# An eleventh 2 MB weight slot, with tokens and results accumulated in PSUM and small buffers moved

### Which function is being tuned?

```python
def moe(h, w_router, b_router, w_gate, b_gate, w_up, b_up, w_down, b_down):
    t = h.reshape(B * T, D)                                   # 288 x 1024
    logits = (t @ w_router + b_router).astype(jnp.float32)
    top_v, top_i = lax.top_k(logits, TOP_K)                   # 4 of 32
    probs = jax.nn.softmax(top_v, axis=-1)
    comb = jnp.sum(jax.nn.one_hot(top_i, N_EXPERTS) * probs[..., None], axis=1)
    y = jnp.zeros((B * T, D), jnp.float32)
    for e in range(N_EXPERTS):
        gate = jnp.minimum(t @ w_gate[e] + b_gate[e], SWIGLU_LIMIT)
        up = jnp.clip(t @ w_up[e] + b_up[e], -SWIGLU_LIMIT, SWIGLU_LIMIT)
        hid = (up + 1.0) * gate * jax.nn.sigmoid(gate * SWIGLU_ALPHA)
        y = y + comb[:, e:e + 1] * (hid @ w_down[e] + b_down[e])
    return y
# x = x + moe(rms_norm(x, g_moe), ...); y_prompt, y_sample = rms_norm(x, g_final)
```

### Which lines change?

`SLOTS` goes from 10 to 11; the new slot lies in `arena` with the two that were there at its end. To make room, the residual and the results of the 256 prompt tokens stay in four banks of PSUM (`psX`, `psY`) from the routing to the final norm, the scatter accumulates there, and VectorE adds only the tail (the 32 sample tokens). The dispatch goes to the banks of gate and up, the picks are transposed in two steps into the banks of down, and small buffers move. The core of the diff:

```diff
-SLOTS = 10
-TURN = (2, 3, 4, 5, 6, 7, 8, 9, 0, 1)
+SLOTS = 11
+TURN = (2, 3, 4, 5, 6, 7, 8, 9, 10, 0, 1)
+APART = (5, 7)
-EARLY = (6, 7)
+EARLY = (7, 8)
...
 def asked(load):
-    return load | 1 if load // 12 in WHOLE else load
+    low, high = slot_of(load & ~1), slot_of(load | 1)
+    return load | 1 if load // 12 in WHOLE and high == low + 1 and low not in APART else load
...
         SPARE = 27096 - (SLOTS - 8) * SLOT
-        y = part(arena, 8448, 2, D)
-        y_tail = arena[:, 8192:8448]
-        gf_row = ring[:, 4 * SLOT:4 * SLOT + D]
+        y_tail = const[:, 1300:1556]
+        gf_row = arena[:, SPARE:SPARE + D]
-        h_tok = part(arena, 14592, 2, D)
-        gT = part(arena, 17664, 2, TOK)
+        h_tok = part(arena, 8960, 2, D)
+        gT = (after_x[:, 2560:2560 + TOK], const[:, 256:256 + TOK])
+        psGU = ps[:, 4:6, :].rearrange("p b f -> p (b f)")
+        psY_of = (psX, psY)
...
# SyncE, experts
-                    if q in WHOLE:
+                    if asked(load_of(q, n, 0)) == load_of(q, n, 1):
-                        elif not (opening and n == 5):
+                        elif not opening:
                             wait_used(r, load - SLOTS)
-                        elif opening and n == 5:
+                        elif opening and load >= SLOTS:
                             for k in range(4):
-                                sp.wait_ge(S["used"], 4 * c + k + 1)
+                                sp.wait_ge(S["used"], 4 * (load - SLOTS) + k + 1)
...
# TensorE, before the routing
             for j in range(2):
                 for k in range(KT):
-                    last = nc.tensor.transpose((psX, psY)[j][:, k * P:(k + 1) * P], xT[:, k, j * P:(j + 1) * P], ident)
+                    last = nc.tensor.matmul(psY_of[j][:, k * P:(k + 1) * P], xT[:, k, j * P:(j + 1) * P], ident,
+                                            start=(k % 4 == 0), stop=True, skip_group_check=True)
...
# TensorE, scatter_tile
-                    out = (psY, psX)[j][:, h * 512:(h + 1) * 512]
-                    last = nc.tensor.matmul(out, gT[:, h, j * P:(j + 1) * P], ye[h], start=True, stop=not biased, skip_group_check=True)
+                    out = psY_of[j][:, h * 512:(h + 1) * 512]
+                    last = nc.tensor.matmul(out, gT[h][:, j * P:(j + 1) * P], ye[h], start=False, stop=not biased, skip_group_check=True)
...
# TensorE, step
                 multiply(psG, in_xe(1), 2, half, True)
                 pe.wait_ge(S["hid_ready"], 2 * s + 1)
-                pe.wait_ge(S["y_added"], s * PARTS + 3)
                 turn_hid(0)
-                for p in range(2):
-                    for j in range(TT):
-                        ins = nc.tensor.transpose(psY[:, p * 512 + j * P:p * 512 + (j + 1) * P],
-                                                  wpick[:, j, p, :, :].rearrange("t a c -> t (a c)"), ident)
-                ins.then_inc(S["wpickT_done"], 1)
+                pe.wait_ge(S["y_added"], s + 1)
+                turn_wpick(psD, 0)
+                multiply(psG, in_xe(1), 2, rest, True)
+                pe.wait_ge(S["hT_ready"], 2 * s + 1)
+                turn_wpick(psT, 1)
+                biases(1)
+                multiply(psU, in_xe(1), 3, range(KT), False, "up_done")
...
-                multiply(psG, in_xe(1), 2, rest, True)
-                biases(1)
-                multiply(psU, in_xe(1), 3, range(KT), False, "up_done")
-                pe.wait_ge(S["hT_ready"], 2 * s + 1)
+                pe.wait_ge(S["gT_ready"], 2 * s + 2)
                 multiply(psD, in_hT(0), 4, half, True)
...
-                    dispatch(psX)
+                    dispatch(psGU)
...
# ScalarE, after the routing, and the closing
-            for j in range(2):
-                copy(y[:, j, :], (psX, psY)[j]).then_inc(S["y_added"], 1)
...
-                act.wait_ge(S["wpickT_done"], s + 1)
-                copy(gT, psY.rearrange("p (a t) -> p a t", a=2)[:, :, 0:TOK]).then_inc(S["gT_ready"], 1)
+                for p in range(2):
+                    act.wait_ge(S["wpickT_done"], 2 * s + p + 1)
+                    copy(gT[p], (psD, psT)[p][:, 0:TOK]).then_inc(S["gT_ready"], 1)
...
-                    square(2 * j + 1, y[:, j, 0:512], sq_half[:, 2 * j:2 * j + 1])
+                    square(2 * j + 1, psY_of[j][:, 0:512], sq_half[:, 2 * j:2 * j + 1])
...
# VectorE
             def add_up(s):
                 dve.wait_ge(S["scat_done"], s * PARTS + 1)
                 nc.vector.tensor_tensor(y_tail, y_tail, psD[:, 0:256], ALU.add).then_inc(S["y_added"], 1)
-                add_tile(s, 0)
-
-            def add_tile(s, j):
-                for h in range(2):
-                    at = slice(h * 512, (h + 1) * 512)
-                    dve.wait_ge(S["scat_done"], s * PARTS + (2 * j + h + 2))
-                    nc.vector.tensor_tensor(y[:, j, at], y[:, j, at], (psY, psX)[j][:, at], ALU.add).then_inc(S["y_added"], 1)
```

More of the change, by code:

```diff
@@ L61 @@
 VECW = 86 + CT * TAPS
-CONST = dict(ones=(0, 128), ident=(128, 128), before=(256, 128), mean64=(384, 128), iota=(512, 64), istack=(576, 64),
+CONST = dict(ones=(0, 128), ident=(128, 128), before=(256, 128), mean64=(384, 128), istack=(512, 64), iota=(576, 64),
              causal=(640, 128), causal_s=(768, 128), levels=(896, 6 * 64), of_sample=(1280, 8), not_sample=(1288, 8),
@@ L171, in build @@
         SPARE = 27096 - (SLOTS - 8) * SLOT
+        misc = sb("misc", [P, 672])
         ring = sb("ring", [P, RING * SLOT])
@@ L176, in build @@
         const = sb("const", [P, CONSTW])
-        vec = sb("vec", [P, VECW])
+        vec = misc[:, 0:VECW]
         slot = [part(ring, i * SLOT, KT, 512) for i in range(RING)]
@@ L204, in build @@
         eps = sb("eps", [P, 3])
[L205 to L208, removed]
+        rs = misc[:, 210:210 + TOK]
+        PC = part(misc, 498, CT, NC - 1)
+        PCs = part(misc, 514, CT, NB)
+        shift_out = part(misc, 546, RW, 1 + NB)
         amax = const[:, 1230:1239]
@@ L250, in build @@
         b_down = arena[2 * NE:3 * NE, 13056:14080]
-        gf_tail = ring[:, 4 * SLOT + D:4 * SLOT + D + 256]
+        gf_tail = arena[:, SPARE + D:SPARE + D + 256]
         h_tail = arena[0:2 * TAIL, 14080:14592]
-        h_tok = part(arena, 14592, 2, D)
-        hexT = (part(arena, 16640, 4, 2, CAP), part(arena, 17152, 4, 2, CAP))
-        gT = part(arena, 17664, 2, TOK)
[L256 to L262, removed]
+        h_tok = part(arena, 8960, 2, D)
+        hexT = (part(arena, 11008, 4, 2, CAP), part(arena, 11520, 4, 2, CAP))
+        x_tail = part(arena, 12032, KT, TAIL)
+        logit_parts = rs
+        combT = arena[2 * NE:3 * NE, 14080:14080 + TOK]
+        one_e = part(misc, 32, 2, CAP)[0:2 * NE]
+        pick = part(misc, 210, TT, 2, CAP)
+        wpick = part(arena, 8192, TT, 2, 2, CAP)
+        ye = (arena[:, 12032:12544], arena[:, 12544:13056])
         after_x = xT[:, :, :].rearrange("p k t -> p (k t)")
         xe = part(after_x, 0, KT, 2, CAP)
-        gmin, sig, ug, hid = (after_x[:, at:at + 512] for at in (1024, 1536, 2048, 2560))
-        y_out = (after_x[:, 2048:3072], after_x[:, 0:1024])
-        w_r = part(arena, 18528, KT, NE)
+        gmin, sig, ug = (after_x[:, at:at + 512] for at in (1024, 1536, 2048))
+        gT = (after_x[:, 2560:2560 + TOK], const[:, 256:256 + TOK])
+        y_out = (arena[:, SPARE + 2 * SLOT:SPARE + 2 * SLOT + D], after_x[:, 0:1024])
+        w_r = (part(const, 780, KT // 2, NE), part(const, 384, KT // 2, NE))
         b_r = const[:, 640:672]
@@ L422, in _ @@
             sp.wait_ge(S["mix_done"], 2)
-            sp.dma_start(w_r, A["w_router"]).then_inc(S["router_in"], 16)
+            for c in range(2):
+                sp.dma_start(w_r[c], A["w_router"][:, 4 * c:4 * c + 4, :]).then_inc(S["router_in"], 16)
             sp.dma_start(b_r, A["b_router"].broadcast_to([P, NE])).then_inc(S["router_in"], 16)
@@ L435, in _ @@
                 i = slot_of(load)
-                sp.dma_start(weights(i), (A["w_gate"], A["w_up"])[load // 2 % 2][load // 4, :, load % 2 * SLOT:(load % 2 + 1) * SLOT]).then_inc(slot_in[i], 16)
+                w, p = MATRICES[load // 2]
+                sp.dma_start(weights(i), w[p, :, load % 2 * SLOT:(load % 2 + 1) * SLOT]).then_inc(slot_in[i], 16)
             fill("cache_v", 0, ("q_ps", 4))
@@ L455, in final_rows @@
                 for d in range(4):
-                    sp.dma_start(gf_tail[TAIL * d:TAIL * (d + 1)], A["g_final_row"][:, 256 * d:256 * (d + 1)].broadcast_to([TAIL, 256])).then_inc(S["ext_ld"], 16)
+                    for rows in ([slice(8 * i, 8 * i + 8) for i in range(4)] if d == 0 else [slice(TAIL * d, TAIL * (d + 1))]):
+                        sp.dma_start(gf_tail[rows], A["g_final_row"][:, 256 * d:256 * (d + 1)].broadcast_to([rows.stop - rows.start, 256])).then_inc(S["ext_ld"], 16)
             def wait_used(r, load):
@@ L516, in _ @@
                     with sp.If(n > r * CAP):
+                        sp.wait_ge(S["out_sent"], r * (16 * PARTS))
```

(59 more changed lines are left out.)

30 lines of the change are left out of this document (16 added, 14 removed).

### Where does the old version spend its time?

One profiled execution on the slowest core, in us unless ns is written; L12 is line 12 of the kernel. 1 busy time (PEld: TensorE's weight loads), 2 busy tenths in 40 slices (PEclk: granted clock), 3 DMA queues, 4 the chain that ended last, 5 costly groups with the idle time before them and its releaser, 6 DMA issues.

```text
span 1296.7 us, 18479 instructions
## 1 busy us (share of the span) xinstructions
PE 1266.0 (98%) x8160; PEld 622.9 (48%) x8160; DVE 412.8 (32%) x837; ACT 192.3 (15%) x353; POOL 11.7 (1%) x31
## 2 busy tenths in 40 slices
PE   9999999999999999999999999999999899999996
PEld 7777865677773443434434343443433243443432
DVE  4987745443132122221222123122221212112122
ACT  4115322221121010000101000010000000010002
POOL 0001000000000000000000000000000000000000
PEclk9999999999999999999999999999999999999999
DMA  9333041498979999999999999999999999999995
GB/s 323 130 106 143 4 141 58 161 390 344 419 310 406 428 429 435 431 428 432 432 431 430 430 434 428 432 431 429 430 433 433 427 432 432 430 431 433 423 425 211
DMA packets 30333, 464.66 MB, mean 358 GB/s; under 512 B 7328, under 2 KB 8864, under 8 KB 12464
## 3 DMA queue, kind: packets, MB, share of 16 engines
q1 hardware_dynamic: 29600, 459.53, 84.4%
q0 software_dynamic: 656, 3.96, 0.7%
HBM read 458.34 MB, written 5.14 MB: 357 GB/s over the span
## 4 chain that ended last, share of the span: by engine, by line
PE 78%; DMA 17%; SPq 2%; DVE 1%; ACT 1%; issue 0%; DVEq 0%
PE ps L1195 39%; PE ps L618 26%; DMA ring<-in_w_down 11%; DMA arena<-in_w_down 6%; PE ps L1224 5%; PE ps L1269 3%; SPq L492 2%; PE ps L1206 2%; PE ps L1220 1%; PE ps L1212 1%; PE ps L1317 1%; DVE ring L1616 0%; DMA ring<-in_w_in 0%; PE ps L1257 0%; PE ps L1271 0%
## 5 line engine op out<-in xcount | busy, mean ns | idle before, releaser
L1195 PE MATMUL ps<-ring,xT 128*64 128x512 f32 x1216 | 270.8, 595 | 0.2
L618 PE MATMUL ps<-arena,ring 128*128 128x288 f32 (+3 forms) x1136 | 225.5, 366 | 1.7 <-DMA ring<-in_w_in 1.7
L618 PEld LDWEIGHTS ps<-arena,ring 128*128 128x128 f32 (+1 forms) x1136 | 176.6, 177 | 48.2 <-issue 4.7
L1195 PE MATMUL ps<-arena,xT 128*64 128x512 f32 x832 | 185.5, 595 | 1.4 <-DMA arena<-in_w_gate 0.8
L1371 ACT ACTIVATE arena<-ps 128x512 f32<-128x512 f32 (+5 forms) x136 | 76.4, 570 | 627.6 <-PE ps L1212 359.1
L1195 PEld LDWEIGHTS ps<-ring,xT 128*64 128x64 f32 x1216 | 84.0, 137 | 176.0 <-issue 174.0
L1195 PE MATMUL ps<-ring,arena 128*64 128x512 f32 x640 | 145.6, 602 | 7.6 <-DMA ring<-in_w_down 7.5
L1195 PEld LDWEIGHTS ps<-arena,xT 128*64 128x64 f32 x832 | 57.7, 137 | 121.4 <-issue 119.1
L1195 PE MATMUL ps<-arena 128*64 128x512 f32 x384 | 87.6, 604 | 4.1 <-DMA arena<-in_w_down 4.1
L1195 PEld LDWEIGHTS ps<-ring,arena 128*64 128x64 f32 x640 | 45.0, 138 | 93.2 <-issue 88.4
L2081 DVE TENSOR_TENSOR arena<-arena,ps 128x512 f32<-128x512 f32 x64 | 44.0, 687 | 130.8 <-PE ps L1269 117.9
(11 more groups left out here) (228 smaller groups left out, 764.7 us busy)
## 6 DMA issues: line engine op xcount, KB each, us to landing
ring<-in_w_gate SPq DMA_DIRECT2D x16, 4096.0 KB, 33.3
ring<-in_w_up SPq DMA_DIRECT2D x16, 4096.0 KB, 32.8
ring<-in_w_down SPq DMA_DIRECT2D x14, 4096.0 KB, 34.7
arena<-in_w_down SPq DMA_DIRECT2D x12, 4096.0 KB, 33.7
arena<-in_w_gate SPq DMA_DIRECT2D x10, 4096.0 KB, 30.5
arena<-in_w_up SPq DMA_DIRECT2D x10, 4096.0 KB, 33.2
ring<-in_w_down SPq DMA_DIRECT2D x8, 2048.0 KB, 15.0
arena<-in_w_up SPq DMA_DIRECT2D x6, 2048.0 KB, 26.0
```

Of the source, the lines that this page charges most:

```text
L618: return nc.tensor.matmul(out, lhsT, rhs, start=start, stop=stop)
L1195: last = nc.tensor.matmul(out[AT[h ^ swap], :], lhs(k), part(weights(i), 0, 4, D)[:, k % 4, h * 512:(h + 1) * 512], start=(fresh and k == ...
```

### How fast was the old version?

| what | value |
|---|---|
| median of three runs | 1302.53 us |
| profiled execution, its own time | 1298.47 us |
| its span | 1296.7 us |
| TensorE busy | 1266.0 us (98%) |
| VectorE busy | 412.8 us (32%) |
| ScalarE busy | 192.3 us (15%) |
| moved by DMA | 464.66 MB, 358 GB/s in the mean |
| mean granted clock of TensorE | 0.994 |

### What happened to the run time?

Change in run time: -0.46%.

| | before | after |
|---|---|---|
| median | 1302.32 us (six runs, 1299.23 to 1304.64) | 1296.12 us (six runs, 1294.48 to 1297.34) |
| ratio | | 0.9954, interval 0.9940 to 0.9967 |
| profiled execution, its own time | 1298.47 us | 1297.34 us |
| its span | 1296.7 us | 1295.5 us |
| TensorE busy | 1266.0 us | 1271.5 us |

The kernel is 6.2 us faster by the medians (interval of the ratio: 4.3 to 7.8 us). The profiled execution of before took less than any of its six runs in the table, and that of after is the slowest of its six, so the two spans are only 1.2 us apart. The stages have to be compared one by one.

A forecast was written before the change was run, and what follows sets the result against it. The prediction took weight transfers to bound the kernel from the first expert product to the last, plus a tail. Its sum was 1302.5 - 4.9 - 0.8 + 0.5 = 1297.3 us, range 1293.8 to 1300.6.

The forecast's parts named there:

- The weight transfers set the pace.: From first to last expert product: 16 DMA engines fully busy at 430 and 431 GB/s, TensorE idle 4.1 and 8.2 us.
- The kernel ends when the last weight lands, plus a tail: At the kernel's end: the last weight landing sets it, so time is won only where the DMA now idles.
- The eleventh slot takes one more load before the gap, 4.9 us.: Before the first expert products: one more 2 MB load, 2.10 MB at 431 GB/s, saves 4.9 us.
- It fits into the gap and moves every later landing forward.: Between 378 and 386 us: 6.5 us of DMA time unused; the 4.9 us load fits, later landings come as much earlier.
- Per pair, VectorE's adds were not what the end waited for.: In each expert pair: keeping results in PSUM removes VectorE adds that the end did not wait for; no gain counted.
- In the tail 0.8 us less.: After the last expert product: the square waited for an add of 0.69 us; without it some 0.8 us less.
- The plain products ahead of the routing may put the first product 0.5 us later.: Before routing: transposes become plain matmuls, perhaps delaying the first product and first freed slot about 0.5 us.
- The way to the other side: In 16 pairs: ScalarE copy waits hold TensorE 1.5 us each, 24 us against 17 of slack; near 1309 us; slower 0.06.

### Why was the prediction right, and for half of the gain not for its reason?

The kernel was forecast at 1297.3 us and took 1296.12 us, 6.2 us less than the 1302.32 us of before. Two causes of about equal size make the gain. One, which the forecast had, is the eleventh 2 MB slot: 2.7 or 3.1 us, shown by going back to ten slots with all else kept (ratio to before 0.9975 instead of 0.9954, and 1.0001 instead of 0.9977 in the other order of the buffers). The other, which it had not, is where the change puts its buffers in SBUF: 3.0 or 3.4 us, shown by declaring the new buffer of small things behind the constants instead of ahead of the weight ring (0.9977 instead of 0.9954, and 1.0001 instead of 0.9975). The mean of each pair is uncertain by about 1.8 us.

- "The weight transfers set the pace." Right. In every version of ten slots the time followed the rate: 430.8 GB/s and 900.0 us from the first expert product to the end of the last in the kernel before, 432.1 GB/s and 896.7 us with ten slots in the new layout, 427.6 GB/s and 906.0 us with all loads cut to 2 MB. After the change it is so to a lesser degree: TensorE's idle time between 420 and 1220 us fell from 12.2 to 6.7 us. "The kernel ends when the last weight lands, plus a tail" held for the profile of before, whose last expert product waited 0.30 us for its weights. After the change the last wait for a load ended at 1210.47 us, and TensorE had work without a pause for the 72 us from there to the end of the expert stage. The line of before, and then that of after:

```profile
1281.52 1.08 PE L1195 MATMUL ps<-ring,arena 128*64 128x512 f32 x4 [0.30 <-DMA ring<-in_w_down]
```

```profile
1210.47 5.35 PE L1205 MATMUL ps<-ring,arena 128*64 128x512 f32 x16 [2.60 <-DMA ring<-in_w_down]
```

- "The eleventh slot takes one more load before the gap, 4.9 us." The term was too large by 2 us. With eleven slots 1.8 MB more had been moved by 410 us than with ten, worth 4.1 us at 431 GB/s. But three pairs of loads in eleven can no longer go as one transfer of 4 MB, as the slots are now odd in number and lie in three pieces of SBUF, and split loads run slower: the kernel before with all its loads split took 1309.6 us, 7 us more. Between ten and eleven slots the rate fell from 432.1 to 431.3 GB/s, 1.6 us over the stage. The diff showed the split (`APART` and `asked`); the sum had no term for it.
- "It fits into the gap and moves every later landing forward." It did fit: from 378 to 390 us the DMA idled 4.3 us with eleven slots and 9.4 us with ten. But, as far as the runs tell, most of the gain did not hang on filling it. With the added load held back until the first expert product, so that the DMA idled 7.4 of these 12 us, the kernel took 1297.12 us, only 1.0 us more (by the intervals, less than 3.4 us more). The DMA then ran at 425 GB/s from 390 to 410 us instead of 359, as it no longer met full slots, and by 410 us both had moved nearly the same. So what counts is how many slots lie ahead of TensorE once its first products are through, more than the filling of that stretch.
- "Per pair, VectorE's adds were not what the end waited for." Right. With the adds of 15 pairs cut to one column the kernel before took 1301.59 us beside 1301.71, and four spare adds in each pair put back on VectorE left the ten-slot kernel at 1297.90 us beside its 1299.03.
- "In the tail 0.8 us less." Right: from the last expert product to the end of the span it was 14.1 us and is 13.3 us. Kernels with the old tail had 14.0 to 14.3 us, those with the new one 12.6 to 13.4 us and once 14.2 us.
- "The plain products ahead of the routing may put the first product 0.5 us later." Mis-sized: they took 3.84 us instead of 1.97, that is 1.9 us. With transposes in their place the kernel took 1295.32 us (ratio 0.9953 beside 0.9954), so less than about 3 us hang on it, and perhaps nothing; the intervals, 0.15% either way, don't tell.
- What the sum lacked was the place of the buffers, 3 us: the change declares a new buffer of small things, `misc`, ahead of the weight ring, and the forecast gave this no term. It happened to be about as large as what was overstated in the slot and left out in the products, so that the total came out 1.2 us from the measured one. That was luck. The forecast said 5.2 us of gain and 6.2 were measured, but the parts that it named come, as measured, to about 2.9 + 0.8 - 1.9 = 1.8 us, or 3.7 if the products cost nothing; only with the 3.0 to 3.4 us of the place do they make 4.8 to 7.1 us. With ten slots and `misc` behind the constants, the rest of the change alone came to a ratio of 1.0001, so the tail and the slower products about cancel.
- The way to the other side, waits for ScalarE's copies that hold TensorE 1.5 us in each pair, did not occur: no such wait is among the waits of TensorE in the profile after, and it is busy 793.3 of the 800 us between 420 and 1220 us.

What stays open is why the place matters. The rate of the transfers goes from 430.9 to 432.1 GB/s with ten slots and from 429.7 to 431.3 with eleven when the small buffers come first. But in the kernel before, the same shift of the ring and the arena by 2688 bytes in each partition moved neither the time (1302.29 beside 1302.47 us) nor the rate (430.6 beside 430.8). So it isn't the start of the weight slots alone; it needs something else of the new layout, of which the buffers of the dispatch and the small `misc` itself are candidates. No run told these apart.

### What carries over to other kernels?

Where weight transfers run without a pause, count one more slot as its own bytes at the transfers' rate, once, and charge against it how the loads have to be cut to fit the slots: here 4.1 us came in and 1.6 us went out, by the rates, and 2.9 us were measured. A change that also moves buffers has to be split into the slot and the move before its gain is put down to the slot; a square of two edits does it with three more kernels. A forecast that lands near the time is no proof of its terms.

### What did the runs show of the hardware that was not expected?

- Loads of 4 MB ran at 430.8 GB/s and loads of 2 MB at 427.6 GB/s, with the 16 DMA engines fully busy in both; over the whole kernel 7 us.
- The order in which SBUF buffers were declared changed the rate of the transfers by 0.3% and the time by 3 us in the new layout, and by nothing in the old one. In kernels with the same buffers and loads the rate was the same to 0.1 GB/s with ten slots (432.1 and 432.2; 430.8 and 430.7) and to 0.7 GB/s with eleven (431.0, 431.3, 431.7).
- Sixteen 128x128 transposes in float32 took 1.97 us, and as products by the identity 3.84 us, twice as many records. In the ten-slot kernel in the new layout, whose granted clock was 0.59 from 374 to 378 us, these products took 5.46 us.
